# One copy under a mask in place of multiply and add in the HGRN scores, and longer rounding instructions for the first four weight slices

**Profile.** One profiled execution on the slowest core, in us unless ns is written; L12 is line 12 of the kernel. 1 busy time (PEld: TensorE's weight loads), 2 busy tenths in 40 slices (PEclk: granted clock), 3 DMA queues, 4 the chain that ended last, 5 costly groups with the idle time before them and its releaser, 6 DMA issues.

```text
span 1430.8 us, 21537 instructions
## 1 busy us (share of the span) xinstructions
PE 1309.7 (92%) x8333; PEld 1170.6 (82%) x8333; DVE 769.7 (54%) x1075; ACT 557.2 (39%) x779; POOL 591.4 (41%) x917
## 2 busy tenths in 40 slices
PE   3998999999999999899999999987994999999995
PEld 3998989989888788889999889874993788888872
DVE  5237266372725667622222252233556799988866
ACT  1353431525321455310000001245114688888853
POOL 8598788885535544434444703501000000000042
PEclk9999999999999999999999999998995999999997
DMA  7552333332213221233434600637325899999972
GB/s 233 169 206 90 114 94 106 111 98 74 62 39 102 82 73 52 59 88 104 121 99 127 191 1 10 226 122 282 134 109 191 319 404 411 412 411 412 410 262 98
DMA packets 154962, 240.04 MB, mean 168 GB/s; under 512 B 7728, under 2 KB 112361, under 8 KB 146545
## 3 DMA queue, kind: packets, MB, share of 16 engines
q1 hardware_dynamic: 131616, 177.98, 35.5%
q0 software_dynamic: 15856, 51.53, 10.1%
q10 hardware_dynamic: 7393, 9.20, 1.9%
HBM read 218.80 MB, written 24.60 MB: 170 GB/s over the span
## 4 chain that ended last, share of the span: by engine, by line
PE 49%; ACT 3%; DVE 2%; DMA 1%; issue 1%; DVEq 0%; POOLq 0%; ACTq 0%
PE bank L1182 46%; ACT kv_t L793 1%; PE bank L1647 1%; PE bank L1207 1%; DMA kv_v<-in_cache_mem_v_dram 1%; PE bank L1655 0%; DMA expert_rows<-y_out 0%; PE bank L1510 0%; ACT pT L793 0%; ACT hs L1164 0%; DMA xg<-x_scratch,table 0%; DMA ya<-expert_rows,ints 0%; ACT hs L1160 0%; DVE x_tok L2402 0%; DVE x_tok L2409 0%
## 5 line engine op out<-in xcount | busy, mean ns | idle before, releaser
L2149 DVE TENSOR_TENSOR expert_weights_lo<-expert_weights,expert_weights_hi 128x2048 fp32r<-128x2048 f32 x96 | 218.3, 2289 | 35.8 <-ACT expert_weights_hi L1073 34.7
L1073 ACT ACTIVATE expert_weights_hi<-expert_weights 128x2048 fp32r<-128x2048 f32 x96 | 182.6, 1916 | 15.0 <-PE bank L1182 15.0
L2465 POOL TENSOR_TENSOR mixer_weights_lo<-mixer_weights,mixer_weights_hi 128x256 fp32r<-128x256 f32 x208 | 176.2, 877 | 4.3
L1182 PE MATMUL bank<-x_hi,gate_weights_hi 128*128 128x288 f32 x512 | 163.0, 318 | 9.1 <-ACT gate L952 8.5
L1182 PE MATMUL bank<-x_hi,gate_weights_lo 128*128 128x288 f32 x512 | 151.6, 296 | 0.0
L1182 PE MATMUL bank<-x_lo,gate_weights_hi 128*128 128x288 f32 x512 | 151.6, 296 | 0.0
L1182 PE MATMUL bank<-x_hi,mixer_weights_hi 128*128 128x288 f32 x448 | 138.1, 308 | 0.9 <-ACT q_all L833 0.9
L1182 PE MATMUL bank<-x_hi,mixer_weights_lo 128*128 128x288 f32 x448 | 135.1, 301 | 0.0
L1182 PE MATMUL bank<-x_lo,mixer_weights_hi 128*128 128x288 f32 x448 | 134.9, 301 | 0.0
L1182 PE MATMUL bank<-ob,branch_weights 128*128 128x288 f32 (+1 forms) x512 | 134.5, 405 | 0.0
L2461 POOL CAST mixer_weights_hi<-mixer_weights 128x256 fp32r<-128x256 f32 x208 | 89.5, 471 | 100.9 <-PE bank L1182 80.9
(11 more groups left out here) (450 smaller groups left out, 3238.6 us busy)
## 6 DMA issues: line engine op xcount, KB each, us to landing
expert_weights<-in_e_wg_dram SPq DMA_DIRECT2D x32, 1024.0 KB, 9.7
expert_weights<-in_e_wu_dram SPq DMA_DIRECT2D x32, 1024.0 KB, 9.8
expert_weights<-in_e_wd_dram SPq DMA_DIRECT2D x32, 1024.0 KB, 9.6
mixer_weights<-in_w_in_dram SPq DMA_DIRECT2D x36, 512.0 KB, 4.2
gate_weights<-in_w_in_dram SPq DMA_DIRECT2D x32, 512.0 KB, 4.0
branch_weights<-in_w_branch_dram SPq DMA_DIRECT2D x32, 256.0 KB, 3.8
kv_k<-in_cache_mem_k_dram POOLq DMA_DIRECT2D x8, 1024.0 KB, 7.5
kv_v<-in_cache_mem_v_dram POOLq DMA_DIRECT2D x8, 1024.0 KB, 6.1
```

The costliest lines, as they stand in the source:

```text
L1073: act.activation(w_hi[n % HIS][:], w_raw[n % RAW][:], ACT.Copy).then_inc(w_hi_done, 1)
L1182: return pe.matmul(out, lhsT, rhs, start=start, stop=stop)
L2149: dve.tensor_tensor(w_lo[n % RAW][:], w_raw[n % RAW][:], w_hi[n % HIS][:].bitcast(F32), ALU.subtract).then_inc(w_lo_done, 1)
L2465: ins = pool.tensor_tensor(z_lo[n % Z_RAW][:, cols], z_raw[n % Z_RAW][:, cols], z_hi_of(n)[:, cols].bitcast(F32), ALU.subtract)
```

**Timings so far.**

| what | value |
|---|---|
| median of 3 runs | 1430.16 us (1429.19 to 1436.43) |
| the profiled execution, its own time | 1432.76 us |
| its span in the trace | 1430.8 us |
| granted TensorE clock, mean | 0.963 |
| PE busy | 1309.7 us (92%) |
| DVE busy | 769.7 us (54%) |
| POOL busy | 591.4 us (41%) |

**Task.**

```python
z = jnp.einsum('btd,de->bte', x, p['w_in']) + p['b_in']
u, v, yg, xb, c, q, f, i, go, gz = jnp.split(z, SPLIT_POINTS, axis=-1)
...
def step(S, inp):                      # hgrn2, 4 heads of 128
    qc, kc, vc, lfc = inp
    bcum = jnp.cumsum(lfc, axis=1)
    o_inter = jnp.einsum('bthk,bhkv->bthv', qc * jnp.exp(bcum), S)
    diff = bcum[:, :, None] - bcum[:, None, :]
    decay = jnp.exp(jnp.where(mask, diff, -jnp.inf))
    att = jnp.einsum('bthk,bshk,btshk->bhts', qc, kc, decay)
    o_intra = jnp.einsum('bhts,bshv->bthv', att, vc)
```

**Modification.** The levels' results are no longer multiplied by the mask into `att_m` and then added to `att`; one instruction copies the bank into `att` where the mask is not 0 (the mask's float bits taken as integers). The semaphore `hg_att` goes; PE waits for the last level's banks to be free instead. On POOL, the first four slices (n below `Z_RAW` = 4) are rounded and subtracted by one instruction of 1024 columns each, the others as before in four of 256 (`STEP`).

```diff
                 elif what == "out":
-                    pe.wait_ge(hg_att, h + 1)
+                    released(f"L{h}{len(LEVELS) - 1}")
+                    released(f"M{h}{len(LEVELS) - 1}")
                     released(f"U{h}")
...
                             ps, fr = arrived(dve, name)
-                            o = att_m[0:rows, a:z]
-                            dve.tensor_tensor(o.rearrange("p (a c) -> p a c", c=shape[1]),
-                                              ps[0:rows, 0:z - a].rearrange("p (a c) -> p a c", c=shape[1]),
-                                              cview(C_MASK + P * l, rows, shape), ALU.mult).then_inc(fr, 1)
+                            dve.copy_predicated(att[0:rows, a:z].rearrange("p (a c) -> p a c", c=shape[1]),
+                                                cview(C_MASK + P * l, rows, shape).bitcast(I32),
+                                                ps[0:rows, 0:z - a].rearrange("p (a c) -> p a c", c=shape[1])).then_inc(fr, 1)
                             released(name)
-                            s = att[0:rows, a:z]
-                            ins = dve.tensor_tensor(s, s, o, ALU.add)
-                            if l == len(LEVELS) - 1 and a:
-                                ins.then_inc(hg_att, 1)
-                            else:
-                                link(ins)
...
-            def pieces_of(size):
-                return [slice(at, at + STEP) for at in range(0, size, STEP)]
+            def pieces_of(n):
+                step = STEP if n >= Z_RAW else 1024
+                return [slice(at, at + step) for at in range(0, 1024, step)]
...
-                for cols in pieces_of(1024):
+                for cols in pieces_of(n):
                     ins = pool.tensor_copy(z_hi_of(n)[:, cols], z_raw[n % Z_RAW][:, cols])
...
-                for cols in pieces_of(1024):
+                for cols in pieces_of(n):
                     ins = pool.tensor_tensor(z_lo[n % Z_RAW][:, cols], z_raw[n % Z_RAW][:, cols],
                                              z_hi_of(n)[:, cols].bitcast(F32), ALU.subtract)
```

More of the change, by code:

```diff
@@ L584, in trunk @@
                                                 sem("hgrn_tail_log"), sem("hgrn_tail"), sem("hgrn_keys"))
-        hg_vm, hg_sub, hg_exp, hg_x, hg_att, hg_rs, hg_done = (
+        hg_vm, hg_sub, hg_exp, hg_x, hg_rs, hg_done = (
             sem("hgrn_values_masked"), sem("hgrn_level_log"), sem("hgrn_level_decay"), sem("hgrn_level_scaled"),
-            sem("hgrn_scores"), sem("hgrn_rms"), sem("hgrn_head_done"))
+            sem("hgrn_rms"), sem("hgrn_head_done"))
         hg_stored = sem("hgrn_states_stored")
```

**Outcome.** New time over old: 0.9876, so faster.

The changed kernel takes 1413.74 us (median of 4, 1411.53 to 1416.46), the kernel before in the same comparison 1432.99 us. The medians lie 19.3 us apart; the ratio of the comparison is 0.9876 with a 95% interval of 0.9849 to 0.9903: faster by 1.24%, about 17.7 us. The profiled execution is the longest of the four, with a span of 1414.6 us against 1430.8 us before, 16.2 us less.

What follows compares the result with a forecast made beforehand. PE was taken to set the time nearly everywhere, so only its waits could shorten: 1430.2 us less 1.7 at the start and 7 in the HGRN levels gives about 1421.5 us, between 1414 and 1429.

Steps and rivals of the forecast that it cites:

- the term for the start: At the start, where PE waits for POOL's four slices: six of eight instruction starts saved per slice, some 1.7 us in all.
- that term: HGRN levels: without the add, most of PE's 11.6 us of waits for the scaled operands should go, 7 us or so.
- a remainder: HGRN levels: part of PE's waits for the scaled operands stays where exponential and scaling follow each other; no size given.
- the contest with DVE: At the start: POOL's longer instruction may stand better against DVE; nothing was counted for it.
- A masked copy as long as multiply and add together: HGRN levels: copy takes 1.6 us, the 11.6 us of waits stay, 1428.5 us; chance of within 0.5% was 0.33.
- long POOL instructions hold up DVE's normalisation: At the start: lengthens PE's waits; with a copy over 2 us, about 1440 us; chance of slower 0.06.

**Why the prediction had the mechanism right and half the size.**

The forecast was 1421.5 us, 8.7 us or 0.6% faster, with a range of 1414 to 1429. The change measured 1.24% faster, about 17.7 us, at 1413.7 us, which is 0.3 us below the range. Both of its parts act where the forecast put them; the term for the start was sized too small, and a higher granted clock, about half of the gain, was not in the sum.

**The main cause.** In the HGRN levels one masked copy of 741 ns replaces a multiply of 684 ns and an add of 917 ns, 28 times. DVE's work in that stretch falls from 179.3 to 152.7 us, and PE, which waits for DVE's scaled operands, is idle there for 13.5 us in place of 19.7. With the copy alone, and no gain at the start, the kernel is faster by 1.14% (0.91 to 1.36%), and PE's idle time there is 13.9 us. That the length of DVE's work is the cause is shown by three kernels that never add: with one multiply of no use ahead of each copy PE's idle time is 15.4 us, with a longer one in three parts 16.8, with two 22.7, more than the add gave. The add's traffic beside POOL, the other candidate, did slow POOL (260.0 us busy in the stretch against 253.5), but PE waited 4.8 us for POOL there before and 4.9 after. Some 0.7 to 1.3 us of the 6.2, an estimate from the kernels without the add, may be the add's own.

**The size of that term was about right.** Forecast: "7 us or so" of PE's 11.6 us of waits go, since several adds lie between two waits. Measured: the waits fell to 5.6 us, by 6.0, and the idle time of the stretch by 6.2. The copy was put at 684 ns and took 741. That a remainder stays was right; how it depends on DVE's length is seen from the other side: one multiply back, 16 us of DVE, costs only 2.0 us of PE's idle time.

**The term for the start was too small.** Forecast: 1.7 us, from 0.07 us per start of a POOL instruction, an estimate with no row behind it, and nothing for the contest with DVE. In the pair of traces the first 128x288 product came 3.7 us earlier, 3.1 of them idle time (24.7 to 21.6 us). With the long instructions alone it came 5.2 us earlier, 2.3 of them idle time and the rest busy time at a granted clock of 1.00 in place of 0.95, and the kernel was faster by 0.40% (0.21 to 0.58%), 5.7 us. Two things were missed in the work itself. First, a start costs twice what I took: with DVE not in the way, four casts of 256 columns take 1.42 us and one of 1024 takes 1.03, four subtractions take 2.77 and one takes 2.34, which makes 0.13 and 0.14 us for each start saved, some 3.3 us for four slices. The Trainium skill (GPSIMD Engine Reference, section Elementwise — side-by-side cycle accounting) gives 4497 ns for a two-input float32 instruction of 2048 columns on POOL; half of that, 2.25 us, is an estimate for 1024 columns, and the trace has 2.34. Second, the pieces lost time against DVE: POOL's four slices end 5.35 us earlier, some 2 us more than the starts explain. The timeline of DVE in the changed kernel shows the other side of the contest:

```profile
13.29 2.72 DVE L1770 SCALAR_TENSOR_TENSOR x_tok<-x_tok,small,lng 128x1024 f32<-128x1024 f32 x1
...
22.38 3.22 DVE L1773 SCALAR_TENSOR_TENSOR x_tok<-x_tok,small,lnb 128x1024 f32<-128x1024 f32 x1
...
30.11 1.28 DVE L1773 SCALAR_TENSOR_TENSOR x_tok<-x_tok,small,lnb 128x1024 f32<-128x1024 f32 x1
```

The same kind of instruction takes 1.28 us undisturbed and 2.72 or 3.22 when it starts inside one of POOL's long subtractions (12.59 to 14.93 and 21.27 to 24.51 us): it ends about 1.1 us behind the subtraction's end both times. So DVE normalised its fourth tile by 31.39 us and not by 28.78, and PE's waits for the tokens at the start rose from 14.5 to 16.1 us, while those for POOL fell from 8.0 to 3.3: 3.1 us less together. The Trainium skill (SBUF — State Buffer, section SBUF: two separate sides) says that the port pair of these two engines is "an exclusive lock, not a bandwidth split", held for the whole instruction by whichever starts first, where the DVE instruction has two inputs in SBUF and POOL's reads SBUF. Both hold here, and the 1.1 us behind the subtraction's end, both times, agree with it.

**What was not in the sum.** PE's busy time fell for the same products: by 5.6 us over the pair of traces (1309.7 to 1304.1), 4.5 of them in the HGRN stretch (338.6 to 334.1), at a granted clock of 0.97 there in place of 0.96. Single traces scatter: in the seven of this study PE's busy time in the stretch lies between 329.7 and 338.6 us. But the granted clock of every execution is on record, and its mean is 0.968 in the four of the changed kernel (0.965 to 0.971) and 0.962 in 25 of the kernel before (0.958 to 0.966); the copy alone had 0.968 in four, beside 0.961 in twelve of the kernel before. That is 0.7% of some 1307 us of PE's busy time, about 9 us, an estimate; with the 10.6 us of idle time it makes 19.6, and the medians lie 19.3 us apart. So the higher clock belongs to the change and is no luck of one trace, and it is about half of what was gained. It is not the copy as such that brings it: two multiplies ahead of each copy had 0.965. The kernels with less idle time of PE were granted more, from 0.962 at 121 us to 0.968 and 0.969 at 115 us and less, though not in strict order; what raises the clock is not shown. Last, 1.5 us of the 16.2 came between the first expert product and the end, where a wait of 1.2 us for gathered rows is missing after the change; nothing in the change touches that part.

**Rivals.** A masked copy as long as multiply and add together (1.6 us), which would have left 1428.5 us, did not come; it took 741 ns. That long POOL instructions hold up DVE's normalisation came true, at 1.6 us of PE's waits, but was outweighed by POOL's own gain.

**What to carry to other kernels.**

When an engine off the main path is made shorter, take the gain from the wait of the main engine and not from the busy time saved: 26.7 us less of DVE gave PE 6.2 us back, and the curve is flat at its good end, so the first microseconds saved are worth most. A result that goes to disjoint places under a 0/1 mask can be copied under the mask, at about the price of one multiply (741 ns against 684). Splitting an instruction of POOL into pieces is a decision about who wins beside DVE: whole ones paid here while PE waited for POOL. That pieces are right where PE waits for DVE is a guess; no run here tries whole ones in the HGRN levels. And where a change measures more than its waits explain, compare the granted clock of all executions on both sides before looking for a further wait.

**What the runs showed of the hardware.**

- A copy under a mask from a PSUM bank, 128x512 float32 with a mask broadcast over four blocks, takes 741 ns, the multiply of the same operands 684 ns.
- POOL pays 0.13 to 0.14 us for each further instruction of a split one, and 2.34 us for a 1024-column float32 subtraction when DVE leaves it alone.
- DVE instructions of the same kind that start inside a long POOL subtraction stretch from 1.28 us to 2.72 and 3.22 us. An add of 128x512 with both operands in SBUF took 0.69 us with POOL idle and 1.28 when it started just behind a POOL subtraction; the masked copies from PSUM took 0.76 at most.
- The granted clock, averaged over an execution, was 0.958 to 0.966 in 25 executions of the kernel before and 0.965 to 0.971 in four of the changed one.
- Three multiplies of 176, 176 and 160 columns from PSUM have 331 ns (176 columns) and 312 ns (160) each in the records, but the three take 0.81 us together: their records overlap, so the durations of single instructions on DVE can't be added.
